# A hybrid decoder block's MLP up projection with token rows out, its result turned through a scratch array

## What was changed

The up projection now has tokens stationary (128 at a time) and 512 weight columns moving, so its hidden values come out as token rows. A unit holds half of the contraction of a whole chunk; two units make a chunk, in one PSUM pair. ScalarE applies relu from PSUM into `hid_nat`, VectorE squares it and transposes it in 32 x 32 blocks into `hid_blocks`, four DMAs write these to the scratch array `hid_turned` in pieces of 32 elements, and one DMA reads the turned array back to `hid_t`, from which ScalarE and VectorE make the high and low parts in `act_c`. Three up chunks are computed before the first down chunk; then each round has two down units and two up units, and the last three chunks have down units alone. SyncE issues these transfers in one queue with the weight loads. The last two down units are taken in another order. Long runs of removed lines, which stand in the listing above, are left out.

```diff
--- before.py
+++ after.py
@@ -29,16 +29,19 @@
 U_QK, U_NAT, U_GATE, U_RET, U_MOBA, U_OUT, U_MLP, U_END = 0, 8, 18, 26, 30, 32, 36, 68
-O_QK, O_NAT, O_GATE, O_RET, O_MOBA, O_OUT, O_UP = 0, 8, 13, 21, 25, 29, 33
-S_QK, S_GATE, S_RET, S_MOBA, S_OUT, S_UP = 0, 8, 16, 20, 22, 26
+O_QK, O_NAT, O_GATE, O_RET, O_MOBA, O_OUT = 0, 8, 13, 21, 25, 29
+S_QK, S_GATE, S_RET, S_MOBA, S_OUT = 0, 8, 16, 20, 22
 MLP_CHUNKS = 8
 WARM_UP = 7
 FIRST_UNITS = 3
 PIECE = 1024
-UP_A, DOWN_A, UP_B, DOWN_B = (2, 9), (3, 9), (0, 10), (1, 10)
+UP_AHEAD = 3
+U_DOWN = U_MLP + 2 * UP_AHEAD
+DOWN_A, DOWN_B, UP_A, UP_B = (2, 10), (3, 10), (0, 11), (1, 11)
+ROUNDS = MLP_CHUNKS - UP_AHEAD
 LAST_A, LAST_B = (2, 16), (3, 16)
@@ -82,12 +85,18 @@
     units += [w_ret_o[:, :, 256 * n:256 * n + 256] for n in range(4)]
     units += [w_moba_o[:, :, 512 * n:512 * n + 512] for n in range(2)]
     units += [w_out[:, :, 256 * n:256 * n + 256] for n in range(4)]
-    units += [w_up[:, :, 0:256], w_up[:, :, 256:512]]
-    for c in range(MLP_CHUNKS - 1):
-        for half in range(2):
-            up = 512 * (c + 1) + 256 * half
-            units += [w_up[:, :, up:up + 256], w_down[:, 4 * c + 2 * half:4 * c + 2 * half + 2, :]]
-    units += [w_down[:, 28:30, :], w_down[:, 30:32, :]]
+    def up(c):
+        return [w_up[:, 4 * half:4 * half + 4, 512 * c:512 * c + 512] for half in range(2)]
+    def down(c):
+        return [w_down[:, 4 * c + 2 * half:4 * c + 2 * half + 2, :] for half in range(2)]
+    for c in range(UP_AHEAD):
+        units += up(c)
+    for c in range(MLP_CHUNKS):
+        units += down(c)
+        if c + UP_AHEAD < MLP_CHUNKS:
+            units += up(c + UP_AHEAD)
     return np.stack([u.reshape(P, UNIT) for u in units], axis=1)
@@ -100,11 +109,12 @@
     return np.concatenate([xt, first.reshape(P, 4, QUARTER)], axis=2).transpose(1, 0, 2)
-def hybrid_block(nc, x, start, col_rows, weights, normf_g, consts, turned, out):
+def hybrid_block(nc, x, start, col_rows, weights, normf_g, consts, turned, hid_turned, out):
     x_v = x[0].rearrange("(t p) d -> p t d", p=P)
     out_v = out[0].rearrange("(t p) d -> p t d", p=P)
     xt_v = start.rearrange("q p c -> p q c")[:, :, 0:2 * T]
     turned_v = turned.rearrange("(t p) d -> p t d", p=P)
+    hid_to = hid_turned.rearrange("(b i) (g a j) -> a i g b j", b=4, a=4, j=32)
     turned_to = turned.rearrange("(t j) (k a i) -> a j k t i", j=32, a=4, i=32)
     with ExitStack() as ctx:
@@ -151,8 +161,9 @@
         gates = staged[:, :].rearrange("p (g t) -> p g t", g=16)
-        up_sum = qk[:, 0:2, :]
-        up_sqr = qk[:, 2:4, :]
+        hid_nat = staged[:, 0:PIECE].rearrange("p (t f) -> p t f", t=2)
+        hid_blocks = staged[:, PIECE:2 * PIECE]
+        hid_t = staged[:, 2 * PIECE:3 * PIECE].rearrange("p (t f q) -> p t f q", t=2, f=4)
         merged = qk[:, 8:12, :].rearrange("p (m k) t -> p m k t", m=2)
         diag = scratch[:, 0, 0:T]
         ret_junk = gates[:, 15, :]
@@ -230,6 +241,10 @@
         x2_made = sem("x2_made")
         x2_sq = sem("x2_sq")
         hid_made = sem("hid_made")
+        hid_relu = sem("hid_relu")
+        hid_blocked = sem("hid_blocked")
+        hid_out = sem("hid_out")
+        hid_back = sem("hid_back")
         hid_hi = sem("hid_hi")
         hid_lo = sem("hid_lo")
         down_made = sem("down_made")
@@ -330,29 +345,59 @@
             sp.wait_ge(moba_made, HEAD_PAIRS)
             sp.dma_start(gf, normf_g.rearrange("(a d) -> a d", a=1).to_broadcast([P, D])).then_inc(gf_loaded, 16)
-            for u in range(U_OUT, U_MLP + 2):
+            for u in range(U_OUT, U_DOWN + 4):
                 load(*unit(u))
...
+            def hidden_to_memory(c):
+                sp.wait_ge(hid_blocked, 2 * c + 2)
+                if c > 0:
+                    sp.wait_ge(hid_back, 16 * c)
+                for a in range(4):
+                    blocks = hid_blocks[32 * a:32 * a + 32, :].rearrange("p (g b j) -> p g b j", b=4, j=32)
+                    sp.dma_start(hid_to[a], blocks).then_inc(hid_out, 16)
+            def hidden_back(c):
+                sp.wait_ge(hid_out, 64 * c + 64)
+                if c > 0:
+                    sp.wait_ge(hid_lo, 2 * c)
+                sp.dma_start(staged[:, 2 * PIECE:3 * PIECE], hid_turned).then_inc(hid_back, 16)
+            hidden_to_memory(0)
+            load(*unit(U_DOWN + 4))
+            load(*unit(U_DOWN + 5))
+            hidden_back(0)
+            hidden_to_memory(1)
+            load(*unit(U_DOWN + 6))
+            load(*unit(U_DOWN + 7))
+            hidden_back(1)
+            hidden_to_memory(2)
+            load(*unit(U_DOWN + 8))
             sp.wait_ge(blocks_made, 4)
             for a in range(4):
                 sp.dma_start(turned_to[a], x2_blocks[32 * a:32 * a + 32, :, :].rearrange("p k (t i) -> p k t i", i=32)
                              ).then_inc(blocks_out, 16)
-            chunk(2)
+            load(*unit(U_DOWN + 9))
+            load(*unit(U_DOWN + 10))
             sp.wait_ge(blocks_out, 64)
             sp.wait_ge(xt_lo, 2 * KD)
             sp.dma_start(nat_b[:, :, :], turned_v).then_inc(x2_back, 16)
-            with sp.Fori(3, MLP_CHUNKS - 1) as c:
-                chunk(c)
+            load(*unit(U_DOWN + 11))
+            hidden_back(2)
+            for r in range(ROUNDS - 2):
+                hidden_to_memory(UP_AHEAD + r)
+                load(DOWN_A[0], DOWN_A[1] + 3 + r)
+                load(DOWN_B[0], DOWN_B[1] + 3 + r)
+                load(UP_A[0], UP_A[1] + 3 + r)
+                load(UP_B[0], UP_B[1] + 3 + r)
+                hidden_back(UP_AHEAD + r)
+            hidden_to_memory(MLP_CHUNKS - 2)
             load(*LAST_A)
             load(*LAST_B)
+            hidden_back(MLP_CHUNKS - 2)
+            hidden_to_memory(MLP_CHUNKS - 1)
+            hidden_back(MLP_CHUNKS - 1)
             for t in range(2):
                 for n, made in enumerate((y_first, y_second)):
                     sp.wait_ge(made, t + 1)
@@ -568,48 +613,51 @@
                 x2_hi(n)
             make_hi(*unit(U_OUT + 3 + AHEAD))
...
+            def hidden_hi(c, half):
+                if half == 0:
+                    act.wait_ge(hid_back, 16 * c + 16)
+                if c > 0:
+                    act.wait_ge(units_used, min(U_END - 4, U_DOWN - 4 + 4 * c) + half + 1)
+                into = act_c[:, 2 * half:2 * half + 2, 0, :].rearrange("p f (t q) -> p t f q", t=2)
+                nc.scalar.copy(into, hid_t[:, :, 2 * half:2 * half + 2, :]).then_inc(hid_hi, 1)
+            def relu(c, p):
+                act.wait_ge(units_used, U_MLP + 2 * c + 2 if c < UP_AHEAD else U_DOWN + 4 * (c - UP_AHEAD) + 4)
+                if c > 0:
+                    act.wait_ge(hid_blocked, 2 * c)
+                for t in range(2):
+                    nc.scalar.activation(hid_nat[:, t, :], pair[p][:, t, :], ACT.Relu).then_inc(hid_relu, 1)
+            for u in range(U_MLP, U_DOWN):
+                if u in (U_MLP + 2, U_MLP + 4):
+                    c = (u - U_MLP) // 2 - 1
+                    relu(c, (c + 1) % 2)
+                if u == U_DOWN - 1:
+                    hidden_hi(0, 0)
+                    hidden_hi(0, 1)
+                make_hi(*unit(u + AHEAD))
+            relu(UP_AHEAD - 1, 1)
+            for r in range(ROUNDS):
+                make_hi(UP_B[0], UP_B[1] + r)
+                make_hi(DOWN_A[0], DOWN_A[1] + 1 + r)
+                hidden_hi(1 + r, 0)
+                make_hi(DOWN_B[0], DOWN_B[1] + 1 + r)
+                hidden_hi(1 + r, 1)
+                make_hi(UP_A[0], UP_A[1] + 1 + r)
+                relu(UP_AHEAD + r, 1)
+            make_hi(*unit(U_END - 3))
+            hidden_hi(MLP_CHUNKS - 2, 0)
+            make_hi(*unit(U_END - 2))
+            hidden_hi(MLP_CHUNKS - 2, 1)
+            make_hi(*unit(U_END - 1))
+            x2_squares(0)
+            x2_squares(1)
+            hidden_hi(MLP_CHUNKS - 1, 0)
+            hidden_hi(MLP_CHUNKS - 1, 1)
             def y(t):
                 act.wait_ge(x3_rstd, t + 1)
@@ -921,50 +969,48 @@
             for n in range(4):
                 x2_turn(n)
...
+            def hidden(c):
+                if c > 0:
+                    dve.wait_ge(hid_out, 64 * c)
+                for t in range(2):
+                    dve.wait_ge(hid_relu, 2 * c + t + 1)
+                    nc.vector.tensor_tensor(hid_nat[:, t, :], hid_nat[:, t, :], hid_nat[:, t, :], ALU.mult
+                                            ).then_inc(hid_made, 1)
+                    dve.wait_ge(hid_made, 2 * c + t + 1)
+                    nc.vector.transpose(hid_blocks[:, 512 * t:512 * t + 512], hid_nat[:, t, :]).then_inc(hid_blocked, 1)
+            def hidden_lo(c, half):
+                dve.wait_ge(hid_hi, 2 * c + half + 1)
+                parts = act_c[:, 2 * half:2 * half + 2, :, :].rearrange("p f h (t q) -> p h t f q", t=2)
+                nc.vector.tensor_tensor(parts[:, 1, :, :, :], hid_t[:, :, 2 * half:2 * half + 2, :],
```

(90 more changed lines are left out.)

## The computation

```python
for layer in range(DEPTH):            # DEPTH 1, 256 tokens, D_MODEL 1024, D_FF 4096
    h = rms_norm(x, norm1_g[layer])
    ...                               # retention and block attention branches, gated, merged
    x = x + merged @ w_out[layer]
    h2 = rms_norm(x, norm2_g[layer])
    x = x + jnp.square(jax.nn.relu(h2 @ w_up[layer])) @ w_down[layer]
return rms_norm(x, normf_g)
```

## Baseline

| what | value |
|---|---|
| time, median of 3 runs | 413.08 us (412.75 to 413.54) |
| the profiled execution's own time | 413.55 us |
| its span in the trace | 411.8 us |
| TensorE matmul busy | 403.2 us (98%) |
| TensorE weight load busy (overlaps) | 345.1 us (84%) |
| VectorE busy | 274.5 us (67%) |
| ScalarE busy | 209.8 us (51%) |
| GpSimd busy | 40.4 us (10%) |
| DMA share, moved | 54.8% of 16 engines, 79.17 MB |
| granted TensorE clock, mean | 0.997 of full speed |
| stretch 240 to 390 us: TensorE busy | 150.0 of 150 us |

### Profiler output for the unedited kernel

The page is one execution under the profiler, slowest core; times in us unless marked ns, Lnnn a source line. Parts: engine busy times, 40 slices in busy tenths (PEclk is TensorE's granted clock), DMA queues, the critical chain, the costliest instruction groups (busy, mean ns, idle before and its releaser), DMA issues.

```text
span 411.8 us, 5461 instructions
## 1 busy us (share of the span) xinstructions
PE 403.2 (98%) x2150; PEld 345.1 (84%) x2150; DVE 274.5 (67%) x291; ACT 209.8 (51%) x266; POOL 40.4 (10%) x30
## 2 busy tenths in 40 slices
PE   8999999999999999999999999999999999999994
PEld 6888888887888888888988888888888888888873
DVE  5766765555877878557679798665556656655524
ACT  6765454433664755694437384344444334444423
POOL 0000780000023324200300000000000000000001
PEclk9999999999999999999999999999999999999998
DMA  8996855565424423936236459985555555550002
GB/s 324 415 420 246 306 162 200 180 227 181 175 103 161 146 102 118 341 118 212 83 119 232 161 205 276 335 307 205 197 181 170 183 189 202 204 204 0 0 0 103
DMA packets 21010, 79.17 MB, mean 192 GB/s; under 512 B 9728, under 2 KB 9984, under 8 KB 12544
## 3 DMA queue, kind: packets, MB, share of 16 engines
q1 hardware_dynamic: 20848, 78.91, 54.8%
q10 hardware_dynamic: 144, 0.02, 0.0%
HBM read 76.82 MB, written 2.10 MB: 192 GB/s over the span
## 4 chain that ended last, share of the span: by engine, by line
PE 93%; DVE 2%; issue 1%; DMA 1%; ACT 1%; POOL 1%; POOLq 0%; DVEq 0%
PE pair L1032 34%; PE pair L1035 17%; PE pair L1064 13%; PE heads L1256 10%; PE retv L1256 5%; PE work L1256 5%; PE pair L1093 3%; PE pair L1098 1%; DMA cols<-col_rows_dram 1%; PE heads L1125 1%; PE work L1144 1%; PE heads L1133 1%; DVE w_lo L649 1%; PE work L1151 0%; POOL qk L395 0%
## 5 line engine op out<-in xcount | busy, mean ns | idle before, releaser
L649 DVE TENSOR_TENSOR w_lo<-w_raw,w_hi 128x2048 fp32r<-128x2048 f32 x65 | 154.6, 2380 | 47.7 <-ACT w_hi L406 47.7
L406 ACT CAST w_hi<-w_raw 128x2048 fp32r<-128x2048 f32 x65 | 124.1, 1911 | 23.4 <-PE pair L1064 22.1
L1032 PE MATMUL pair<-act_b,w_hi 128*128 128x512 f32 x320 | 80.5, 391 | 0.0
L1032 PE MATMUL pair<-act_a,w_hi 128*128 128x512 f32 x272 | 70.6, 399 | 0.3 <-DVE staged L881 0.3
L1032 PEld LDWEIGHTS pair<-act_b,w_hi 128*128 128x128 f32 x320 | 58.1, 188 | 10.7
L1032 PEld LDWEIGHTS pair<-act_a,w_hi 128*128 128x128 f32 x272 | 48.9, 188 | 10.5 <-issue 1.2
L1064 PE MATMUL pair<-w_hi,act_a 128*128 128x512 f32 x160 | 49.6, 390 | 0.0
L1035 PEld LDWEIGHTS pair<-act_b,w_lo 128*128 128x128 f32 x320 | 44.2, 190 | 3.5
L1035 PE MATMUL pair<-act_b,w_lo 128*128 128x256 f32 x320 | 45.2, 282 | 0.0
L1256 PE MATMUL heads<-w_hi,act_c 128*128 128x512 f32 x128 | 42.3, 391 | 0.2 <-DVE act_c L933 0.2
L1035 PEld LDWEIGHTS pair<-act_a,w_lo 128*128 128x128 f32 x272 | 37.6, 190 | 3.1
(11 more groups left out here) (127 smaller groups left out, 458.5 us busy)
## 6 DMA issues: line engine op xcount, KB each, us to landing
w_raw<-weights_dram SPq DMA_DIRECT2D x66, 1024.0 KB, 4.7
staged<-start_dram SPq DMA_DIRECT2D x4, 512.0 KB, 4.8
w_raw<-weights_dram SPq DMA_DIRECT2D x2, 512.0 KB, 7.4
nat_b<-x_dram SPq DMA_DIRECT2D x1, 1024.0 KB, 13.9
nat_b<-start_dram SPq DMA_DIRECT2D x1, 1024.0 KB, 7.0
turned_dram<-nat_a SPq DMA_DIRECT2D x4, 256.0 KB, 5.6
nat_b<-turned_dram SPq DMA_DIRECT2D x1, 1024.0 KB, 8.2
out_dram<-nat_b SPq DMA_DIRECT2D x4, 256.0 KB, 2.2
```

The lines of the kernel that those rows point to most:

```text
L406: nc.scalar.copy(w_hi[:, slot, :], w_raw[:, slot, :]).then_inc(hi_made, 1)
L649: nc.vector.tensor_tensor(w_lo[:, slot, :], w_raw[:, slot, :], w_hi[:, slot, :].bitcast(F32), ALU.subtract).then_inc(lo_made, 1)
L1032: nc.tensor.matmul(into[:, :], view_hi[:, k, col:col + P], moving[:, k, :, :], start=(k == 0), stop=False)
```

## On the chip

Slower: a run takes 1.6% more time than it did.

The kernel with the change takes 419.47 us (median; 419.04 to 421.27), the kernel before 413.06 us beside it: ratio 1.0162, 95% interval 1.0148 to 1.0176. It is slower by 6.4 us. The profiled execution took 420.64 us, its span is 418.7 us, 6.9 us more than before.

The account below looks back on a forecast made before the run. The prediction took TensorE's own time plus any new wait to bound the kernel: 413.1 - 1.6 (up units) + 8.4 (stall before down(0)) = 419.9 us, stated as 419.0, range 412.5 to 424.

Parts of the forecast that it names:

- the wait: Start of the MLP's down products: TensorE stalls about 8.4 us before down(0), which starts near 269.5.
- the gain: Up units of the MLP: 16 units save 0.10 us each, 1.6 us, perhaps 2.
- The sum itself: Whole kernel: 413.1 - 1.6 + 8.4 = 419.9 us, stated as 419.0 because waits were taken late.
- That TensorE never waits in the MLP before: MLP of the kernel before: no TensorE wait, so the change is worth TensorE's own time plus any wait created.
- the work of ScalarE and VectorE stays about equal: ScalarE and VectorE: their work stays about equal under the change; no time was put in for it.
- The chain of the first wait: Start of MLP: hidden(0) write lands near 256, split ends near 261.5, read back lands 268, down(0) starts near 269.5.
- The 1.5 us for the half megabyte behind the load: Read back of hidden(0): about 1.5 us more, behind a load of 4.7 us.
- in the steady rounds 22 us lie between a chunk's up and its down product: Steady MLP rounds: 22 us between a chunk's up and down product; the start was called the weak place.
- Round 2: x2's transfer to memory shares the queue; its 256 KB pieces may add up to 3 us, counted as 0.
- The rival: Start of MLP: early writes, overlapping read back, data by 261, no stall, 411.3 us; chance of faster 0.15.
- The tail: End of MLP: its chain fits under the two down products ahead of it, with some 3 us to spare.

## Looking back

### Why the prediction was right, and where its sum was not

The main cause of the measured 6.4 us: at the start of the down projection TensorE stands for 7.25 us, because the first chunk's hidden values, hidden(0), queue on their way through memory behind weight loads of the same queue, once for the write and once for the read back; the matmuls that follow then take 2.3 us longer at half clock. Against that the new form and order of the products gives back about 2.8 us. With the write and the read back of hidden(0) put ahead of those loads, and the transfers of the residual x2 moved to the end, the kernel took 410.37 us, 0.9929 (0.9906 to 0.9952) of the kernel before, with the same amount of data and the same small pieces: the order of the queue is the loss, and the new form and order of the products are a gain of 2.9 us by the times.

- Verdict and time. Forecast was slower, 419.0 us (412.5 to 424.0); measured 419.47 us, ratio 1.0162 (1.0148 to 1.0176). The nearness is partly luck: the wait was put 1.15 us too long, the gain about 1.2 us too small, and the half clock, 2.3 us, was left out; the three cancelled. The sum itself gave 419.9, lowered by 0.9 since the waits had been taken late; the first wait was.
- That TensorE never waits in the MLP before, so that only its own time and new waits count, held but for one wait of 0.17 us near the end. Busy time was 403.2 us before and 403.4 after, with a span 6.9 us longer. That it did not fall is the half clock: with the queue cleared it was 400.7. That the work of ScalarE and VectorE stays about equal held too (209.4 and 272.5 us busy, 209.8 and 274.5 before).
- The chain of the first wait was forecast link by link, and each was found within 1 us: the write of hidden(0) landed at 255.96 (forecast 256), VectorE's making of a weight unit's low part, which waits behind the write, ended at 260.9 (261.5), the read back behind the next load landed at 267.2 (268), and the first down product, down(0), started at 268.67 (269.5). The 1.5 us for the half megabyte behind the load stood in no row; load and read back together took 6.2 us, as summed. The wait came out at 7.25 us where 8.4 was put in, since the chain was 0.8 us early and the third up chunk ended at 261.4, 0.3 us later. Each link was moved alone. With the read back ahead of its load the wait fell to 1.0 us and the time to 415.36; with the write ahead of its load it fell to 3.3 us and the time to 415.71, so VectorE was held by the write.
- That in the steady rounds 22 us lie between a chunk's up and its down product was misread, though no wait came there, as counted. The fourth chunk's up product ended at 292.7 and its down product started at 336.26, 43.5 us later. About 22 us is what the first chunk has: its up product ended near 239.6, and the third up chunk ended at 261.4.
- The missed term: the clock. The sum had none. The granted clock fell to 0.50 in the hole, and the first twelve matmuls behind it took 5.00 us instead of 2.72, 2.3 us more. With matmuls whose result nobody reads in the hole, and the residual's transfers out of the way, the clock stayed at 1.00 and the kernel took 417.72 us, 1.75 us less (2.4 by the traces from the start of the MLP). With the same filler and the residual's transfers left in place it took 419.26 us, no clear gain: in its trace 0.8 us was lost again before the third chunk's down product, and down(0) started 0.5 us later. The Trainium skill says the same of a kernel with short compute between waits for a DMA: TensorE falls back to half clock in the wait and the next stretch of matmuls starts cold (TensorE: Matmul & The Clock Gate, "HAM oscillation — how this bites in real kernels"); this trace agrees, with 0.50 in the windows from 267 to 273 us, TensorE starting again at 268.67.
- The gain was put too small: 1.6, perhaps 2 us, for the up units alone. They gave 2.0 (5.44 us a unit for 5.56, and the first two, in groups of four, 5.62); 0.3 came from down units, 5.44 us instead of 5.46 where no matmul of 256 columns stands ahead, and 0.45 from the last two units. There the kernel before waits for the low part of the last chunk's second half, ready 1.5 us after the first of the two units starts; it is ready 1.5 us after it in the new kernel too, but the new order puts twelve matmuls (2.7 us) ahead of its first use instead of six. With the holes gone the last matmul of the kernel started at 402.57 instead of 405.42, 2.85 us earlier, from the same start of the MLP at 228.51.
- Round 2, which begins with the third chunk's down product: the transfer of the residual could add up to 3 us, and 0 was counted. Right for this kernel, where the read back of the third chunk landed at 311.5 and its product started on time at 314.50. But only as the first wait had pushed TensorE back. With that wait shortened by the read back's place, 2.2 us of waiting stood in round 2, with a second fall of the clock; that is why the read back's place alone gave 4.1 us and not 8.4.
- The rival, that the read back overlaps and no wait is left, with 411.3 us: it did not happen, but the kernel with its queue cleared reached 410.37, so that its price was near.
- The small pieces (128 B; 43,136 packets under 512 B of 55,445, against 9,728 of 21,010 before) were the natural other suspect. Written in 4 KB pieces, with the order kept and the hidden values in a wrong order, the kernel still took 418.50 us with a wait of 5.3 us. The Trainium skill names a fixed cost for each packet as a reason why small descriptors are slow (DMA: Bandwidth & Descriptors, "Why small descriptors are slow (HBM only)"); the trace agrees in direction, a 128 KB write lands in 2.7 us with small pieces and in 2.2 with long ones, and here that is worth 1 us of the 9.5 that were lost.
- The tail was forecast to fit with 3 us to spare: the low part of the last chunk's first half was made at 397.7 and its product started at 401.54, 3.8 us later; that of the second half was made at 403.08, 1.2 us before its first use at 404.26. Both halves waited for TensorE to free the place of the parts and not for the transfer.

### What to carry to other kernels

A round trip through memory that shares a queue with paced loads costs what stands ahead of it in program order, and that includes the waits of those loads: follow the first chunk by hand, from issue to issue, since it had 22 us from its up to its down product here, the chunks of the steady rounds had 43.5, and only the start failed. Two late transfers can hide each other, so a fix of the first is judged only after the next one on the timeline has been looked at; here the first fix gave 4.1 us of 8.4, and both together turned 419.5 us into 410.4. To a hole in TensorE's work add the time at half clock behind it: here 2.3 us to a hole of 7.25, and 1.8 to one of 2.3.

### What the runs showed of the hardware

- A short hole can bring the half clock too, and it can come after the restart. With 7.1 us of idleness the clock was at 0.50 before TensorE started again. After 3.3 us (the write's place moved) and after 2.2 us (the read back's place moved) it fell only after the restart: the window 265 to 266 us reads 0.71 with a restart at 264.49, and 309 to 310 reads 0.76 with one at 307.98. The low stretches cost 1.7 and 1.8 us. After 1.0 us of idleness it did not fall. So 2.2 us of waiting cost 4.1 us in all.
- The cost is not in proportion to the hole: after 5.3 us of idleness (long pieces) TensorE ran 14 matmuls at or near half clock and lost 2.9 us, after 7.1 us it ran 12 and lost 2.3. In both the clock fell while TensorE was idle (the windows 265 to 266 and 266 to 267 read 0.90 and 0.77); with the longer hole more of the low stretch was idle time, which costs nothing further.
- Matmuls of 512 columns keep a pace of 0.227 us, whether the weights or the tokens are stationary. A pair of 512 and 256 columns takes 0.348 us (5.56 us for 16 pairs, before), where the same columns at the pace of the long ones would take 0.340: that is the whole gain of an up unit.
